# A decoder block on one core: another split of the expert rows, the causal mask as a matmul, one head carried over, query chunks in halves

## The diff under test

It changes `PE_SHARE` for heads 0 to 14, carries 33 steps, one head, from the stretch beside the second trunk to the one behind it, moves the rows at which spaces join and leave the ring, and places the reload of x by other rows. The causal mask is added by a matmul with the identity instead of by VectorE. In the choice of experts, TensorE does the scores of head h-1 in front of and between the halves of query chunk h; and the reciprocal of the gate's sum moves from the choice to the weights' step, with the wait for the softmax of the head before ahead of the next write to `best`.

```
-X_UNTIL = 300
-KV_FROM = 296
-XKV_FROM = 500
+X_UNTIL = 275
+KV_FROM = 284
+XKV_FROM = 476
-PE_SHARE = (11,11,11,11,11,11,11,8,8,8,8,8,8,8,8,11,11,11,11,11,11,11,11,11,8,8,8,8,8,8,8,8)
+PE_SHARE = (12,12,12,12,12,10,10,10,5,5,5,5,5,5,5,11,11,11,11,11,11,11,11,11,8,8,8,8,8,8,8,8)
+CARRY = 33
...
-        total = heads * HEAD_STEPS
-        first = blocks[0] * PH * HEAD_STEPS
+        total = heads * HEAD_STEPS + (CARRY if g + 1 == len(GROUPS) else 0) - (CARRY if g + 2 == len(GROUPS) else 0)
+        first = blocks[0] * PH * HEAD_STEPS - (CARRY if g + 1 == len(GROUPS) else 0)
...
@@ def columns_product(..., between=None)
                     ins.then_inc(tl.full[0], 1)
+                    if between and i == 0:
+                        between()
...
                             pe.matmul(tl.ap[:, 0:(b + 1) * P], q_t[0:QK, h, :], k_mla[:, h, 0:(b + 1) * P],
-                                      start=True, stop=True).then_inc(tl.full[0], 1)
+                                      start=True, stop=False)
+                            pe.matmul(tl.ap[:, b * P:(b + 1) * P], ident, const("causal"),
+                                      start=False, stop=True).then_inc(tl.full[0], 1)
...
                 for h in range(PH + 1):
-                    if h < PH:
-                        columns_product(g, "pq", h, blocks, ("pq", g), "f_t")
-                        if h == 0:
+                    if h == 0:
+                        columns_product(g, "pq", 0, blocks, ("pq", g), "f_t")
+                        hook(g)
+                        continue
+                    for i in range(2):
+                        pe.wait_ge(*tile(("pq", g), h - 1, i).free)
+                    for j, b in enumerate(blocks):
+                        tl = open_tile(("ps", h - 1, b))
+                        for i in range(2):
+                            ins = pe.matmul(tl.ap[:, i * KEYS:(i + 1) * KEYS],
+                                            xq_t[:, (h - 1) % 2, i, j * P:(j + 1) * P], sk[:, i, :],
+                                            start=True, stop=True)
+                        ins.then_inc(tl.full[0], 1)
+                        hook(g)
+                        if j == 0:
+                            if h < PH:
+                                columns_product(g, "pq", h, blocks, ("pq", g), "f_t", lambda: hook(g))
+                            else:
+                                hook(g)
                             hook(g)
-                    if h >= 1:
-                        for i in range(2):
-                            pe.wait_ge(*tile(("pq", g), h - 1, i).free)
-                        for j, b in enumerate(blocks):
-                            tl = open_tile(("ps", h - 1, b))
...
-                            for _ in range(1 if j else 3):
-                                hook(g)
...
@@ ScalarE: the same order (queries' first half, gates, hook, second half, two hooks)
...
@@ VectorE, expert_step
                 elif step == TOPK:
+                    dve.wait_ge(soft_ready.sem, head + 1)
+                    link(nc.vector.reciprocal(gate_scale[:, head:head + 1], gate_sum[:, head:head + 1]))
                     dve.wait_ge(gelu_ready, head + 1)
...
@@ VectorE, choose_pairs
+                if b * PH + h:
+                    dve.wait_ge(soft_ready.sem, b * PH + h)
                 link(nc.vector.max(best[:, 0:8], pairs))
...
-                dve.wait_ge(soft_ready.sem, b * PH + h + 1)
-                link(nc.vector.reciprocal(gate_scale[:, b * PH + h:b * PH + h + 1],
-                                          gate_sum[:, b * PH + h:b * PH + h + 1]))
...
@@ VectorE, attention
-                        own = tl.ap[:, b * P:(b + 1) * P]
-                        link(nc.vector.tensor_tensor(own, own, const("causal"), ALU.add))
...
@@ GpSimd, gathers
-                            if head * 2 * TOPK + row == X_UNTIL + 8 + 3 * (b - GROUPS[-1][0]):
+                            if head * 2 * TOPK + row == X_UNTIL + 18 + b - GROUPS[-1][0]:
                                 reload_x(b)
```

More of the change, by code:

```diff
@@ L596, in rows_product, with columns_product @@
                 release(g, kind, n, tl)
-            def columns_product(g, kind, n, blocks, tag, src):
+            def columns_product(g, kind, n, blocks, tag, src, between=None):
                 w = weights(g, kind, n)
@@ L1153, in _, with empty_queries @@
                 hook(g)
-                for h in range(PH + 1):
-                    if h < PH:
[L1156 to L1162, removed]
+                def empty_queries(h, i):
+                    tl = tile(("pq", g), h, i)
+                    act.wait_ge(*tl.full)
+                    empty(tl, xq_t[:, h % 2, i, 0:nb * P], tl.ap[:, 0:nb * P])
+                for i in range(2):
+                    empty_queries(0, i)
+                hook(g)
+                for h in range(1, PH + 1):
+                    hook(g)
+                    if h < PH:
+                        empty_queries(h, 0)
+                    gates(h - 1, blocks[0])
+                    hook(g)
+                    if h < PH:
+                        empty_queries(h, 1)
+                    for _ in range(nb):
                         hook(g)
-                        gates(h - 1, blocks[0])
-                        for _ in range(nb + 1):
-                            hook(g)
             for _ in range(PH * (len(GROUPS[-1]) - 1)):
```

## The program it belongs to

```
def peer_ffn(a, w_pq, sub_keys, u_experts, v_experts):
    t = a.reshape(T, D)
    q = (t @ w_pq).reshape(T, PEER_HEADS, 2, PEER_DKEY // 2)
    s = jnp.einsum('thpd,pkd->thpk', q, sub_keys)
    top_s, top_i = lax.top_k(s, PEER_TOPK)                 # 16 of 128, for both halves
    cand = top_s[:, :, 0, :, None] + top_s[:, :, 1, None, :]
    best_s, best_c = lax.top_k(cand.reshape(T, PEER_HEADS, 256), PEER_TOPK)
    expert = i1 * PEER_KEYS + i2                           # i1, i2 gathered from top_i by best_c
    gate = jax.nn.softmax(best_s, axis=-1)
    act = gelu(einsum('thkd,td->thk', u_experts[expert], t))
    return einsum('thk,thkd->td', gate * act, v_experts[expert])

h = h + hybrid_mixer(rmsnorm(h, g_mix), ...)
h = h + memory_cross_attention(rmsnorm(h, g_xattn), rmsnorm(mem, g_mem), ...)
h = h + peer_ffn(rmsnorm(h, g_ffn), ...)
return rmsnorm(h, g_final)
```

## Baseline

| | before |
|---|---|
| time, median of 3 runs | 1874.89 us (1873.62 to 1875.79) |
| time of the profiled execution | 1873.32 us |
| its span | 1870.2 us |
| TensorE busy | 1299.2 us (69%) |
| VectorE busy | 1306.0 us (70%) |
| ScalarE busy | 400.4 us (21%) |
| GpSimd busy | 1005.8 us (54%) |
| gathered by GpSimd's queue | 537.99 MB, 72.4% of 16 DMA engines |
| chain that ended last | TensorE 40%, VectorE 40%, DMA 6%, issue 6% |

### Profiler output for the unedited kernel

The page is one execution under the profiler, slowest core; times in us unless marked ns, Lnnn a source line. Parts: engine busy times, 40 slices in busy tenths (PEclk is TensorE's granted clock), DMA queues, the critical chain, the costliest instruction groups (busy, mean ns, idle before and its releaser), DMA issues.

```text
span 1870.2 us, 16659 instructions
## 1 busy us (share of the span) xinstructions
PE 1299.2 (69%) x4534; PEld 837.4 (45%) x4534; DVE 1306.0 (70%) x2774; ACT 400.4 (21%) x1029; POOL 1005.8 (54%) x1030
## 2 busy tenths in 40 slices
PE   7799899946667768798688897477565554454433
PEld 6588677824335334466455565243332222121111
DVE  1112312388888887777777777789779998977776
ACT  4422212211112423322213212112111121010201
POOL 0000000077654656766666774667767777777774
PEclk9799899978878878899899998797787777777777
DMA  6142332399987989999999999899989999999997
GB/s 210 51 145 104 119 113 70 134 376 420 384 290 264 347 339 362 419 389 413 420 421 420 420 420 404 334 378 419 419 339 380 403 404 401 410 420 420 420 420 305
DMA packets 166284, 623.10 MB, mean 333 GB/s; under 512 B 23216, under 2 KB 23472, under 8 KB 157232
## 3 DMA queue, kind: packets, MB, share of 16 engines
q0 software_dynamic: 147744, 537.99, 72.4%
q1 hardware_dynamic: 18448, 84.06, 11.9%
HBM read 619.88 MB, written 2.10 MB: 333 GB/s over the span
## 4 chain that ended last, share of the span: by engine, by line
PE 40%; DVE 40%; DMA 6%; issue 6%; POOL 4%; ACT 4%; POOLq 0%; DVEq 0%; ACTq 0%
DVE rows L1260 15%; PE psum L529 13%; PE psum L593 7%; PE psum L607 6%; PE psum L730 5%; DVE kv_space L1260 4%; DVE h_sb L1275 4%; DMA rows<-in_u_experts,expert 3%; POOL rows L1593 3%; PE psum L558 2%; PE psum L623 2%; DVE xkv_space L1260 2%; PE psum L632 1%; DVE psum L1275 1%; DMA kv_space<-in_v_experts,expert 1%
## 5 line engine op out<-in xcount | busy, mean ns | idle before, releaser
L1593 POOL DMA_INDIRECT rows<-in_u_experts,expert x371 | 374.8, 1010 | 568.9 <-DVE expert L1365 383.1
L529 PE MATMUL psum<-rows,diag 128*128 128x512 f32 x876 | 436.2, 648 | 243.1 <-ACT diag L946 191.9
L1260 DVE CUSTOM_DVE_ANT_0 rows<-rows,psum 128x1024 f32<-128x1024 f32 x371 | 434.1, 1218 | 12.9 <-DMA rows<-in_u_experts,expert 9.0
L1593 POOL DMA_INDIRECT rows<-in_v_experts,expert x371 | 352.0, 949 | 148.6 <-issue 85.7
L529 PEld LDWEIGHTS psum<-rows,diag 128*128 128x128 f32 x876 | 177.2, 209 | 474.8 <-issue 237.7
L607 PE MATMUL psum<-a_t,w_ring 128*128 128x256 f32 x768 | 175.5, 389 | 4.5 <-DVE a_t L1223 4.5
L607 PEld LDWEIGHTS psum<-a_t,w_ring 128*128 128x128 f32 x768 | 149.9, 196 | 29.9 <-issue 9.6
L529 PE MATMUL psum<-kv_space,diag 128*128 128x512 f32 x196 | 99.5, 655 | 75.5 <-ACT diag L946 51.9
L593 PE MATMUL psum<-w_ring,a_t 128*128 128x256 f32 (+1 forms) x704 | 150.5, 375 | 0.9 <-DVE a_t L1223 0.6
L1275 DVE SCALAR_TENSOR_TENSOR h_sb<-rows,pick_w,h_sb 128x1024 f32<-128x1024 f32 x110 | 141.3, 1285 | 4.7 <-DMA rows<-in_v_experts,expert 0.3
L593 PEld LDWEIGHTS psum<-w_ring,a_t 128*128 128x128 f32 x704 | 131.5, 192 | 21.3 <-issue 5.1
(11 more groups left out here) (166 smaller groups left out, 1594.0 us busy)
## 6 DMA issues: line engine op xcount, KB each, us to landing
w_ring<-in_w SPq DMA_DIRECT2D x70, 1024.0 KB, 7.6
rows<-in_u_experts,expert POOLq DMA_INDIRECT x371, 7.1
rows<-in_v_experts,expert POOLq DMA_INDIRECT x371, 8.2
w_ring<-in_w SPq DMA_DIRECT2D x4, 576.0 KB, 3.6
h_sb<-in_x SPq DMA_DIRECT2D x4, 512.0 KB, 5.9
out<-h_sb SPq DMA_DIRECT2D x4, 512.0 KB, 6.8
kv_space<-in_u_experts,expert POOLq DMA_INDIRECT x89, 9.8
kv_space<-in_v_experts,expert POOLq DMA_INDIRECT x83, 7.6
```

The lines of the kernel that those rows point to most:

```text
L529: ins = pe.matmul(banks[SUM_BANK + i][:, :], diag[:, (turn_no - 1) % DIAGS, :], ring[s][:, i * 512:(i + 1) * 512], start=start, stop=stop)
L1260: nc.vector.tensor_tensor_reduce(out=ring[s], in0=ring[s], in1=t_psum, scale=1.0, scalar=0.0, op0=ALU.mult, op1=ALU.add, accum_out=dots[:, ...
L1593: nc.gpsimd.indirect_dma_start(ring[s], None, table[0], bass.IndirectOffsetOnAxis(ap=expert[:, head, k:k + 1], axis=0)).then_inc(row_in[s] ...
```

## Expected

The prediction took the gathers, at up to 420 GB/s, to set the end. Gains of 20 us (second choice), 12 us (first stretch) and 5 us (earlier start) sum to 37 us, 35 kept: 1840 us, between 1815 and 1868.

## Measured

The edit cost 0.76% of the run time.

The changed kernel takes 1888.70 us (median, 1884.78 to 1890.93) against 1874.26 us (1873.15 to 1875.79) before: the ratio is 1.0076, 95% interval 1.0063 to 1.0089. It is slower by 14 us; forecast were 1840 us.

The account below looks back on a forecast made before the run.

Parts of the forecast that it names:

- the hole of the second choice: Slices 25 to 35, losing about 37 us of transfer: earlier scores and a head in hand fill most, about 20 us gained.
- the second trunk, with a head fewer beside it: Stretch where one head's steps are taken out: the forecast counted no cost there for carrying that head.
- the first stretch: Slices 11 to 18 (470 to 840 us), first choice and second trunk's start: VectorE relieved of mask and waits, 12 us gained.
- the gathers start 5 us earlier: At the first gathers: first scores no longer wait for the second query chunk (7.3 us a chunk), some 5 us gained.
- 21 more v rows on VectorE in heads 8 to 14: Heads 8 to 14: transfers already full there and VectorE a quarter free, so the extra rows should cost nothing.
- The way to be wrong that it named: Second trunk no sooner, TensorE its limit; rows wait behind trunk operations, the hole moves: 1885 us; slower given 0.11.
- the last dozen of 40 slices hold 420 GB/s: End of the kernel: gathers already run at the full rate of 420 GB/s there, so no time to gain.

## Afterwards

### Why the prediction was wrong

The forecast was a gain of 35 us; the kernel lost 14 us. The main cause is the carried head. With no head carried and the ring's rows of before, and all else changed, the kernel took 1859.07 us; with the head carried, 1888.70 us. The ring's rows alone make no difference: put back in the changed kernel, it took 1889.04 us. So the carried head costs 29.6 us, while the rest of the change saves 15.9 us. The step that failed is the price of the carried head: the forecast counted it only as a gain, part of 20 us at the hole of the second choice, and put what it costs in the second trunk and behind the hole at nothing.

Gathers are counted from 0 here, 32 for each head; gather 512 is the first for the second group's own experts.

- **That the second trunk, with a head fewer beside it, gives back what is taken out of it.** The forecast took this for granted when it counted the filled hole as pure gain, and here it failed. From the last early choice of the first group to the first choice of the second the trunk took 600 us after and 601 us before, though TensorE was 39 us less busy (455 against 494 us). Spread evenly, 33 steps fewer move every later step to another place of the trunk. At the end of one block's attention 191 instead of 204 steps were issued, so eight of head 5's ten v rows on TensorE stood behind a chain of trunk operations, and GpSimd waited 21.6 us for the slot of one of them (the longest such wait is 6.4 us without a carried head). At the end of the retention it waited 11.9 us in the same way. Gather 352 started at 953 us, against 924 us without a carried head. With the head carried as before, but taken out of the plan behind the retention only, the same stretch took 569 us, gather 352 started at 923 us, and the kernel took 1870.26 us: 18.4 of the 29.6 us go with the even spread.
- **That scores ahead of the chunk and a head in hand fill the hole of the second choice, with about 20 us gained.** The hole was filled: GpSimd's wait of 25.3 us for the first experts is gone, and it is the head in hand that fills it, as without one 17.4 us of it stayed. Yet gather 512 started at 1172 us, against 1174 us before, because the trunk's loss had used the gain up. And the carried head has to be worked off beside the choice: from the first to the last of the second group's eight early choices the kernel took 268 us, against 242 us without it. With the head carried late, where the trunk lost nothing, gather 512 started 11 us ahead of the kernel without a carried head, gather 704 was 7 us behind it, and the whole kernel took 11.2 us more. So the head returns less in the hole than it takes behind it. VectorE's load alone doesn't explain that: with two rows more on TensorE in each of the nine heads beside the second choice the kernel was 11.6 us slower, and VectorE waited 49.6 instead of 24.6 us for scores.
- **That the first stretch gains 12 us, from the mask, the reciprocal and the scores.** No such gain arrived by gather 512: without a carried head it started at 1172 us, 2 us ahead of before. The savings of the rest are seen behind it (gather 704 at 1431 instead of 1441 us).
- **That the gathers start 5 us earlier.** They started 6.4 us earlier (370.45 against 376.87 us), and 2 us of that were left at gather 64 (459 against 461 us), as GpSimd waited more for slots there (13.1 against 5.5 us from 370 to 470 us). The new order of scores and chunks still saves 9 us in the changed kernel: with whole chunks in front it took 1897.82 us.
- **That 21 more v rows on VectorE in heads 8 to 14 cost nothing.** Not shown by itself. With all v row shares of before the changed kernel took 1897.01 us, 8 us more, so the new shares together save time; those of heads 8 to 14 alone were not tried.
- **The way to be wrong that it named**, that the trunk comes no sooner and the hole moves, at 1885 us, is what happened; the forecast gave no sum for its 1885 us, so that the number came near shows little. Its reason, that TensorE is the trunk's limit, was at most half right: TensorE was less busy and the trunk equally long, and with the same TensorE work (457 us) in other places it was 31 us shorter. But its load may count as well: with the shares of before, which gave it more rows there (488 us busy), the trunk took 616 us.

The forecast also read the transfer rates too well where it said that the last dozen of 40 slices hold 420 GB/s: before, only five of them reach 419 or 420, and six of the others run at 339 to 410.

The transfer rate by stretch shows the move of the hole. Before:

```profile
560.00:760.00 200.00, 150.13 (x465) 83.51 (x466) 163.02 (x353) 68.02 (x177) 115.69 (x119) 0.84 0.89 334
760.00:960.00 200.00, 166.38 (x661) 115.87 (x661) 155.22 (x274) 47.29 (x103) 132.53 (x136) 0.92 1.01 411
...
1160.00:1420.00 260.00, 166.38 (x493) 94.05 (x492) 214.80 (x558) 45.58 (x121) 173.03 (x176) 0.81 0.95 376
```

After (the last column is GB/s):

```profile
560.00:760.00 200.00, 152.48 (x502) 88.68 (x503) 153.70 (x322) 70.01 (x179) 106.84 (x108) 0.83 0.83 311
760.00:960.00 200.00, 154.41 (x620) 114.03 (x619) 145.86 (x260) 39.49 (x87) 125.08 (x128) 0.86 0.96 380
...
1160.00:1420.00 260.00, 154.79 (x465) 88.78 (x463) 219.13 (x552) 42.94 (x110) 175.25 (x179) 0.79 0.99 393
```

From 560 to 960 us, (334 - 311 + 411 - 380) GB/s over 200 us are 10.8 MB, 26 us of transfer at 420 GB/s; from 1160 to 1420 us 17 GB/s over 260 us, 4.4 MB, came back.

In the changed kernel GpSimd's gathers stood still for 21.6 us behind one slot while TensorE's v rows waited in their place behind trunk matmuls. The Trainium skill (PSUM — Partial Sum Buffer, section "Engine vs sequencer instructions") says that the queues of ScalarE, VectorE and GpSimd are strictly first in, first out, and that matmuls start and complete in program order; the trace agrees, with no gather issued between 691.26 and 713.79 us.

What stays open: no run moved the steps to other places with their number kept. That the places, not the smaller number of early steps, cost the time rests on the run with half a head carried, which took away half as many and was as late at gather 352 (955 us) and slower in all (1892.99 us). Which of the second choice's waits makes a ninth head dearer than its hole was not settled. One candidate: the carried head is the last of its block, and in the kernels with a carry VectorE waits in the second choice for TensorE's last rows of that block before it adds up their sum, 9.6 us in the changed kernel and 9.5 us with the head carried late; without a carried head no such wait falls there. No run took this wait away. The mask and the reciprocal were not tried alone.

### What to carry to other kernels

When steps of one stream are laid at places of another and every engine runs in program order, a change in their number also moves each of them to another place; look which steps then stand behind the long chains, and keep those that hold slots out of them. A filled hole is no gain by itself: follow the count of finished transfers past it, to see whether the work moved into it is paid again where engines are just as tight. And where several parts change together, undo each in the full kernel: here the new order gave 9 us, the new shares 8 us and the ring's rows nothing, while the carried head cost 30 us.

### What the runs showed of the hardware

TensorE's granted clock, a mean over its two levels of 1.2 and 2.4 GHz, was 0.86 of full speed over the second trunk after and 0.90 before, with 455 and 494 us busy. The trunk's large matmuls hardly felt it: the projections' 128x256 matmuls took 385 ns on the mean in that stretch after and 383 ns before. Of the small ones, the 128x64 matmuls of attention took 331 instead of 296 ns, which is 2.9 us for all 112 of them. The gathers, with the weights beside them, never passed 424 GB/s in any stretch of 20 us of the nine traces, and in the four slices before the last of 40 every kernel moved 419 or 420 GB/s.
